# Second block's attention as one stream with its key and query tiles inside, compression in half the products

**Profile.** How to read it: one execution, slowest core, us unless ns; L and a number is a source line. 1 busy time by engine, 2 the same in 40 slices (tenths; PEclk the granted TensorE clock), 3 DMA queues, 4 the chain that set the end, 5 groups by cost and what they waited for, 6 DMA issues and landing times.

```text
span 3966.6 us, 54549 instructions
## 1 busy us (share of the span) xinstructions
PE 3498.2 (88%) x16728; PEld 2754.1 (69%) x16728; DVE 2471.5 (62%) x3716; ACT 1948.4 (49%) x3030; POOL 188.8 (5%) x235
## 2 busy tenths in 40 slices
PE   7899899988899899979966776999999796769996
PEld 5766678766666688768755565788887574558885
DVE  3677566533676566535555555899998426459996
ACT  3366433323366433324433223788887324448884
POOL 0000000000000000000000000111111000001110
PEclk9899999999899899989988887999999898879998
DMA  3211222222211122223200003999999220059994
GB/s 135 90 39 49 75 85 95 85 97 83 80 44 54 65 95 94 86 70 111 95 1 0 0 0 117 330 363 368 360 372 354 85 85 0 0 209 369 382 384 180
DMA packets 162217, 554.05 MB, mean 140 GB/s; under 512 B 28192, under 2 KB 28192, under 8 KB 160800
## 3 DMA queue, kind: packets, MB, share of 16 engines
q1 hardware_dynamic: 142560, 518.69, 36.2%
q0 software_dynamic: 16256, 16.84, 1.3%
q10 hardware_dynamic: 3264, 16.78, 1.1%
HBM read 555.35 MB, written 38.80 MB: 150 GB/s over the span
## 4 chain that ended last, share of the span: by engine, by line
PE 82%; DVE 8%; issue 4%; ACT 4%; DMA 1%; ACTq 0%; DVEq 0%; POOLq 0%; SPq 0%; POOL 0%
PE psum L595 22%; PE psum L597 21%; PE psum L596 21%; PE psum L638 2%; PE psum L832 2%; PE psum L707 2%; PE psum L740 2%; PE psum L952 1%; DVE arena L1912 1%; PE psum L722 1%; PE psum L1039 1%; PE psum L669 1%; PE psum L915 1%; DVE arena L2032 1%; PE psum L958 1%
## 5 line engine op out<-in xcount | busy, mean ns | idle before, releaser
L2197 DVE TENSOR_TENSOR ew_r<-arena,ehigh_r 128x1024 fp32r<-128x1024 f32 x648 | 750.2, 1220 | 17.1 <-ACT ehigh_r L1456 16.8
L595 PE MATMUL psum<-oab_r,highs 128*128 128x512 f32 x1648 | 675.8, 410 | 54.2 <-ACT oab_r L1111 17.5
L1597 DVE TENSOR_TENSOR ring_rounded<-ring,highs 128x1024 fp32r<-128x1024 f32 x302 | 368.6, 1222 | 478.3 <-ACT highs L1104 477.8
L597 PE MATMUL psum<-oab_r,ring_rounded 128*128 128x512 f32 x1648 | 655.3, 398 | 0.0
L1456 ACT ACTIVATE ehigh_r<-arena 128x1024 fp32r<-128x1024 f32 x648 | 631.9, 1053 | 26.5 <-DMA arena<-in_moe_w 14.1
L596 PE MATMUL psum<-h_r,highs 128*128 128x512 f32 x1296 | 512.0, 395 | 0.0
L1104 ACT ACTIVATE highs<-ring 128x1024 fp32r<-128x1024 f32 x302 | 318.1, 1055 | 344.8 <-PE psum L597 322.2
L595 PEld LDWEIGHTS psum<-oab_r,highs 128*128 128x128 f32 x1648 | 313.5, 190 | 161.3 <-DVE h_r L1612 38.3
L595 PE MATMUL psum<-ehigh_r,xT_high_r 128*128 128x512 f32 x864 | 352.4, 408 | 11.2 <-DVE xT_low_r L2201 6.3
L597 PEld LDWEIGHTS psum<-oab_r,ring_rounded 128*128 128x128 f32 x1648 | 312.5, 190 | 68.0
L597 PE MATMUL psum<-ehigh_r,xT_low_r 128*128 128x512 f32 x864 | 341.0, 395 | 0.0
(11 more groups left out here) (354 smaller groups left out, 5850.2 us busy)
## 6 DMA issues: line engine op xcount, KB each, us to landing
arena<-in_moe_w SPq DMA_DIRECT2D x648, 512.0 KB, 5.9
ring<-in_wstream SPq DMA_DIRECT2D x328, 512.0 KB, 3.3
rows_in_m<-arena ACTq DMA_DIRECT2D x4, 2048.0 KB, 9.6
arena<-rows_out_m ACTq DMA_DIRECT2D x8, 1024.0 KB, 8.2
x<-in_xT SPq DMA_DIRECT2D x1, 2048.0 KB, 11.1
result<-x SPq DMA_DIRECT2D x8, 256.0 KB, 2.1
const<-in_const SPq DMA_DIRECT2D x1, 1048.5 KB, 5.1
arena<-rows_in_m,arena POOLq DMA_INDIRECT x58, 6.8
```

Source lines behind the costliest of these rows:

```text
L595: pe.matmul(acc, lhs[0], rhs[0], start=start, stop=False)
L597: return pe.matmul(acc, lhs[1], rhs[0], start=False, stop=stop)
L1597: dve.tensor_tensor(ring_r[:, c % R, :], ring[:, c % R, :], highs[:, c % HIGHS, :].bitcast(F32), ALU.subtract).then_inc(weights_split, seq ...
L2197: TT(ew_r[p], ew[:, p, :], ehigh_r[p].bitcast(F32), ALU.subtract).then_inc(expert_split[mi], 1)
```

**Starting point.**

| what | value |
|---|---|
| median of 3 runs | 3969.2 us (3969.05 to 3970.65) |
| profiled execution | 3968.43 us, span 3966.6 us |
| TensorE busy | 3498.2 us, 88% of the span |
| VectorE busy | 2471.5 us, 62% |
| ScalarE busy | 1948.4 us, 49% |
| mean granted TensorE clock | 0.931 |
| chain that ended last | PE 82%, DVE 8%, ACT 4%, issue 4%, DMA 1% |

**Reference program.**

```python
# first block, each of two layers: compression of keys and of values
blocks = jnp.concatenate([chunks[:, j:j + nc] for j in range(ratio)], axis=2) + pos_emb[None, None, :, None, :]
flat = blocks.transpose(0, 1, 3, 2, 4).reshape(b, nc, g, CMP_LEN * d)     # 31 x 2 rows of 32 * 64
hid = jax.nn.gelu(flat @ w1 + b1, approximate=True)
# first block, each layer: the feed-forward part
return (jax.nn.gelu(a, approximate=True) * val) @ w_down                 # 2816 -> 1024
# second block, second layer: differential attention, 8 heads, two score maps of 64 features each
keys, vals = split(x @ kv_w);  q = x @ w_q
s = einsum('sbhqd,sbhkd->sbhqk', q_blk, keys) * scale                    # s = 0, 1
p = softmax(where(mask, s, -inf));  a = p[0] - lam * p[1]
o = einsum('bhqk,bhkv->bhqv', a, vals)
o = rms_norm_2(o, subln_w) * (1.0 - lam_init);  return o @ w_out
```

**Modification.** In the second block's attention the value slots come first, then the key and query tiles of three heads; the other ten tiles are cut into 80 steps of three products each, which stand between the pairs of heads computed earlier: four steps in each of the first 8 pairs, three in each of the next 16, none in the last 8. The loop becomes one unrolled stream of 32 pairs. The scores take 64 features of keys and queries as they are, with no padded copy; the values are read in place. Each head's square is taken inside the stream, and the tail has no meetings. In the first block the compression takes two steps of 64 features in one product of 128 rows, 16 products in place of 32, two ring slots in place of four, and no zeros are written. Seven high and low parts of the down projection's input are made ahead of the last four up tiles, and its meeting goes. The order of the weights in the ring follows.

```diff
...
-S_LAYER = [13, 4, 8, 16, 8, 8, 2 * PAIRS, PAIRS]
+S_LAYER = [13, 4, 4, 16, 8, 8, 2 * PAIRS, PAIRS]
...
-        blocks = [v[:, 0:2 * NC * 32].rearrange("p (l g c) -> p l g c", l=32, g=2)
+        blocks = [v[:, 0:2 * NC * 16].rearrange("p (l g c) -> p l g c", l=16, g=2)
...
+        spare_r = rounded("spare_r", big[:, PAIRS * T:29 * T].rearrange("p (a t) -> p a t", t=T))
+        EARLY = 29 - PAIRS
+
+        def g_high(k):
+            k %= EARLY + 8
+            return spare_r[:, k, :] if k < EARLY else oab8_r[:, k - EARLY, :]
...
+        NU = 8 * NT
+        FIRST_HEADS = 3
+        QK_TILES = [(dst, hd) for hd in range(8) for dst in (kda, qda)]
+        FILL = [4 if u < 8 else 3 for u in range(24)] + [0] * 8
+        FILL_DONE = {}
+        for _u in range(NU):
+            for _i in range(sum(FILL[:_u]), sum(FILL[:_u + 1])):
+                if _i % KD == KD - 1:
+                    FILL_DONE.setdefault(_u, []).append(_i // KD)
+        SUMS = [(0, 0), (1, 1), (2, 5), (3, 7), (4, 2), (5, 3), (6, 4), (7, 6)]
...
+                    for s in range(2):
                         w = slot().rearrange("p (l c) -> p l c", c=P)
                         for i in range(8):
-                            l = 8 * s + i
+                            two = 8 * s + i
                             mm = pe.matmul(psum[:, kv, 0:2 * NC], w[:, i, :],
-                                           blocks[kv][:, l, :, :].rearrange("p g c -> p (g c)"),
-                                           start=(l == 0), stop=(l == 31))
-                        mm.then_inc(slot_used, seq.step(f"cmp.u{kv}" if s == 3 else None, ch="slot"))
+                                           blocks[kv][:, two, :, :].rearrange("p g c -> p (g c)"),
+                                           start=(two == 0), stop=(two == 15))
+                        mm.then_inc(slot_used, seq.step(f"cmp.u{kv}" if s else None, ch="slot"))
...
-                meet("down")
+
 
                 for k in range(PAIRS):
                     w = [v.rearrange("p (k c) -> p k c", c=P) for v in weights()]
                     pe.wait_ge(dve_done, seq.at(f"down.lo{k}"))
-                    for c in range(KD):
-                        mm = product(psum[:, c, :], [v[:, c, :] for v in w],
-                                     [oab8_r[:, k % 8, :], g_r[:, k, :]],
+                    for c in (range(KD) if k else (4, 5, 6, 7, 0, 1, 2, 3)):
+                        if k == 0 and c == 0:
+                            pe.wait_ge(act_done, seq.at("up2.d3"))
+                        mm = product(psum[:, c, :], [v[:, c, :] for v in w], [g_high(k), g_r[:, k, :]],
                                      k == 0, k == PAIRS - 1)
...
-            for r in range(8):
-                tile("kda", r, (sq3_r, oda_r), first="xda")
-            pe.wait_ge(act_done, seq.at("kda.d7"))
-            token_major("vda0", (sq3_r, oda_r), 512)
-            token_major("vda1", (sq3_r, oda_r), 512, (4, 5, 6, 7))
-            pe.wait_ge(act_done, seq.at("vda.out"))
-            for r in range(8):
-                tile("qda", r, (sq3_r, oda_r))
-            with seq.loop("da", 4) as j:
-                pe.wait_ge(act_done, seq.at("da.q"))
-                pe.wait_ge(dve_done, seq.at("da.v"))
-
...
-            meet("dan")
-            for hd in range(8):
-                pe.wait_ge(act_done, seq.at(f"dan.sq{hd}"))
-                pe.matmul(psum[:, hd, :], ones, sq3[:, hd, :], start=True, stop=True) \
-                    .then_inc(pe_done, seq.step(f"dan.ss{hd}"))
-            pe.wait_ge(dve_done, seq.at("dan.o"))
-            meet("wo2")
+            x_parts = (sq3_r, xlow3_r)
+            token_major("vda0", x_parts, 512, first="xda")
+            token_major("vda1", x_parts, 512, (4, 5, 6, 7))
+            bank_of = [0, 1, 2, 3, 5, 7]
+            for r in range(2 * FIRST_HEADS):
+                if r == 0:
+                    pe.wait_ge(act_done, seq.at("vda0.out"))
+                if r == 4:
+                    pe.wait_ge(act_done, seq.at("vda1.out"))
+                w = [v.rearrange("p (k c) -> p k c", c=P) for v in weights()]
+                for k in range(KD):
+                    mm = product(psum[:, bank_of[r], :], [v[:, k, :] for v in w], [v[:, k, :] for v in x_parts],
+                                 k == 0, k == KD - 1)
+                mm.then_inc(slot_used, seq.step(f"qk.t{r}", ch="slot"))
+            fill_weights = []
+
+            def fill_step(i):
+                n, k = i // KD, i % KD
+                if k == 0:
+                    pe.wait_ge(act_done, seq.at(f"qk.d{2 * FIRST_HEADS + n - 2}"))
+                    fill_weights[:] = [v.rearrange("p (k c) -> p k c", c=P) for v in weights()]
+                mm = product(psum[:, (5, 7)[n % 2], :], [v[:, k, :] for v in fill_weights],
+                             [v[:, k, :] for v in x_parts], k == 0, k == KD - 1)
+                if k == KD - 1:
+                    mm.then_inc(slot_used, seq.step(f"qk.t{2 * FIRST_HEADS + n}", ch="slot"))
+
+            def scores2(u):
+                hd_, qt = u // 4, u % 4
+                if qt == 0:
+                    pe.wait_ge(act_done, seq.at(f"qk.d{2 * hd_ + 1}"))
+                if u >= 2:
+                    pe.wait_ge(act_done, seq.at(f"a{u - 2}.e"))
+                for s_ in range(2):
+                    dims = slice(HD * s_, HD * s_ + HD)
+                    pe.matmul(psum[:, 2 * (u % 2) + s_, 0:(qt + 1) * P], qda[dims, hd_, qt * P:(qt + 1) * P],
+                              kda[dims, hd_, 0:(qt + 1) * P], start=True, stop=True) \
+                        .then_inc(pe_done, seq.step(f"a{u}.S"))
+
+            def turn2(u):
+                pe.wait_ge(dve_done, seq.at(f"a{u}.p"))
+                if u:
+                    pe.wait_ge(act_done, seq.at(f"a{u - 1}.t"))
+                for i in range(u % 4 + 1):
+                    mm = pe.transpose(psum[:, 4, i * P:(i + 1) * P], pda[:, 2 * (u % 3), i * P:(i + 1) * P], ident)
+                mm.then_inc(pe_done, seq.step(f"a{u}.T"))
+
+            def weigh2(u):
+                hd_, qt = u // 4, u % 4
+                pe.wait_ge(act_done, seq.at(f"a{u}.t"))
+                if qt == 0 and hd_:
+                    pe.wait_ge(act_done, seq.at(f"dan.in{hd_ - 1}"))
+                for i in range(qt + 1):
+                    mm = pe.matmul(psum[:, 6, qt * P:(qt + 1) * P], vda[:, i, hd_ * P:(hd_ + 1) * P],
+                                   ptd[:, u % 2, i * P:(i + 1) * P], start=(i == 0), stop=(i == qt))
+                mm.then_inc(pe_done, seq.step(f"a{u}.o"))
+
+            def sums_of(which):
+                for hd_, bank in which:
+                    pe.wait_ge(act_done, seq.at(f"dan.sq{hd_}"))
+                    pe.matmul(psum[:, bank, :], ones, osq[:, hd_, :], start=True, stop=True) \
+                        .then_inc(pe_done, seq.step(f"dan.ss{hd_}"))
+
+            scores2(0)
+            scores2(1)
+            done = 0
+            for u in range(NU):
+                if u + 2 < NU:
+                    scores2(u + 2)
+                steps = list(range(done, done + FILL[u]))
+                done += FILL[u]
+                for i in steps[:-1]:
+                    fill_step(i)
+                turn2(u)
+                for i in steps[-1:]:
+                    fill_step(i)
+                if u:
+                    weigh2(u - 1)
+            sums_of(SUMS[:4])
+            weigh2(NU - 1)
+            sums_of(SUMS[4:])
...
+                def high_g(k):
+                    act.activation(g_high(k), g_ff[:, k, :], ACT.Copy) \
+                        .then_inc(act_done, seq.step(f"down.hi{k}"))
+
                 act.wait_ge(dve_done, seq.at("up.v7"))
+                for k in range(EARLY):
+                    high_g(k)
                 up_pairs("up2", 4, None)
-                meet("down")
-
-                def high_g(k):
-                    act.activation(oab8_r[:, k % 8, :], g_ff[:, k, :], ACT.Copy) \
-                        .then_inc(act_done, seq.step(f"down.hi{k}"))
-
-                for k in range(8):
+                for k in range(EARLY, EARLY + 8):
                     high_g(k)
+                act.wait_ge(dve_done, seq.at("down.g"))
                 for k in range(PAIRS):
                     if k + HIGHS < PAIRS:
                         cast_weights()
-                    if k + 8 < PAIRS:
+                    if k + EARLY + 8 < PAIRS:
                         act.wait_ge(slot_used, seq.at(f"down.t{k}"))
-                        high_g(k + 8)
+                        high_g(k + EARLY + 8)
...
+            def exps2(u):
+                w = (u % 4 + 1) * P
+                act.wait_ge(dve_done, seq.at(f"a{u}.m"))
+                if u >= 3:
+                    act.wait_ge(pe_done, seq.at(f"a{u - 3}.T"))
+                c = dcols[:, u % 4, :]
+                for s_ in range(2):
+                    act.activation(pda[:, 2 * (u % 3) + s_, 0:w], psum[:, 2 * (u % 2) + s_, 0:w], ACT.Exp,
```

(191 more changed lines are left out.)

15 lines of the change are left out of this document (6 added, 9 removed).

**Predicted.** The prediction took TensorE's order of work, or its waits, to set the time in all three changed places. Gains of 63 us (attention), 17 (compression) and 12 (down projection), 92 off 3969, gave about 3876 us, range 3848 to 3908.

**Effect.** The edit saved 2.4% of the run time.

The changed kernel takes 3873.9 us, the median of four runs (3872.1 to 3875.1); the kernel before, timed beside it, takes 3969.4 us. The ratio is 0.9759 with a 95% interval of 0.9747 to 0.977: 95.5 us less. The profiled execution took 3874.0 us with a span of 3872.2 us.

The account below looks back on a forecast made before the run.

Parts of the forecast that it names:

- the second block's attention: From first key product to output projection, 292 us before: forecast sum 229 us, a gain of 63.
- TensorE bounds the 24 pairs that carry products: Second block's attention: TensorE expected to set the pace there, as in the first block's mixed attention, where it is 98.5% busy.
- The price of 110 us: First 24 of 32 pairs: 56 us for ten tiles plus 54 us of the pairs' own clock-scaled work.
- The last eight pairs: End of the second block's stream: they keep the old pace without the loop's restarts, about 26 us.
- The tail: After the second block's pairs: loses the squares and two meetings, from 20.6 us to about 12 us.
- The compression: Half the products and no zero fill give 8.5 us per layer, value blocks still waiting for VectorE: 17 us.
- The down projection: Early high parts close the idle 6.79 us and slow start, 8 us per layer; up tiles cost 2 us: 12 us both layers.
- The strongest way to the other side: Products ahead of transposes lengthen each pair's chain from 4 to 8.5 us; kernel near 3995 us; chance of slower 0.03.

**Why the prediction was right.**

Forecast were 3876 us (3848 to 3908) and measured were 3873.9 us. The forecast gain of 92 us was the sum of three: 63 us in the second block's attention, 17 us in the compression, 12 us at the down projection. Measured were 95.5 us.

**The main cause** is the second block's attention: with that part of the change alone the kernel took 3904.4 us, 65.5 us less than before, out of 95.5 us. It has two parts. With all key and query tiles put back ahead of the stream of pairs (one head and 128 queries each) the kernel took 3898.5 us, so standing ten tiles between the pairs is worth 24.7 us; the other 41 us come from the attention's new form, with nothing inside it. Of those, 12.2 us are the three restarts of the old loop: with the stream stopped after every eighth pair, but without the loop's copies, the kernel took 3910.7 us, that much more than 3898.5 us (13.5 us more in the trace). 8.4 us are the shorter tail (20.6 to 12.2 us in the traces). 9.2 us are the way to the first score (144.8 to 135.6 us with all tiles still ahead): TensorE waited 3.2, 0.7 and 4.8 us there for copies before and does not wait after. The last 9.7 us lie between the stopped stream (117.1 us) and the old loop (126.8 us) and were not tried alone. By the traces they are 4.4 us more of transposes that wait for VectorE, 4.0 us more busy time of TensorE and 1.1 us more of scores that wait; which of them the loop's copies of queries and values cause stays open.

**TensorE bounds the 24 pairs that carry products.** Right: it is busy for 99.85 of 104.3 us, with one wait of 4.4 us at the stream's start, which the forecast did not price. The price of 110 us was 6 us too high all the same. It scaled the busy time of the old loop by its clock, which left in that loop's padded scores of 128 rows; put back into the changed kernel they lengthen the 24 pairs by 3.6 us. The rest of the error was not traced. The last eight pairs were priced at 26 us and took 29.1 us: the transposes wait 6.7 us for VectorE there, where no products cover it, and the granted clock is 0.82. That the errors nearly cancel (229 us forecast for the whole stretch, 225.9 measured) is in part luck.

**The prediction's sum held although its account of the gain was incomplete.** It put the gain of the pairs down to products that fill TensorE's idle time, and named the loop's restarts only for the last eight pairs, without a price. The measured parts are 24.7 us for the filling and 41 us for the rest. And filling is not all that the products do: of their worth in the traces (25.5 us), 13.1 us are idle time and 12.4 us are shorter busy time, with a granted clock of 0.97 in the pairs that carry products and 0.77 in a stream without any. The total came out because it was made from the length of the stretches, start to end, and not from the sum of what each edit saves.

**The unpadded scores** were not priced, and are worth little: with scores of 128 rows in the changed kernel it took 3877.1 us, 3.2 us more, though their busy time rose from 26.9 to 41.9 us; with all tiles ahead of the stream as well, 3897.4 us against 3898.5 us, no difference.

**The tail** was priced at 12 us and took 12.2 us.

**The compression** was priced at 17 us. It was not run alone. The traces show 8.1 us in each layer (32.35 to 24.25 us and 32.36 to 24.27 us), 16.2 us; by subtraction of the other two parts from the whole, 95.5 - 65.5 - 10.1, it is 20 us. At the end of the second layer the traces have the changed kernel 27.6 us ahead and the kernel with the down projection's part alone 10.1 us, which leaves 17.5 us; the other two or three are within the spread of the runs (the interval of the down projection's run is some 4 us to either side). The product count halved as expected, and the wait for VectorE's value blocks stayed (4.70 and 5.20 us). The second half, at a granted clock of 0.50 before and after, took half as long (13.91 and 7.09 us); the first fell only from 7.35 to 5.56 us, because its clock fell from 1.00 to 0.65, which the forecast did not say.

**The down projection** was priced at 8 us a layer less 2 us for up tiles that wait: 12 us for both. Alone it took 3959.5 us, 10.1 us less. Both halves of the step are in the trace: the wait of 6.8 us is gone, and TensorE now waits 2.2 us for weights, 1.6 us of it in the up tiles.

**The strongest way to the other side**, products in TensorE's order that lengthen each pair's chain to 8.5 us, did not come about: the 24 pairs took 104.3 us, 4.35 us each, and after the wait at the start TensorE waited for no other engine in them. VectorE was busy for 74.5 of those 104.3 us and ScalarE for 57.0 us.

**What to carry to other kernels.**

A chain of small steps across engines leaves TensorE idle in gaps; independent products put there in small pieces cost less than they do ahead of it, here 30 us for 55 us of work, and by the traces about half of that saving was shorter busy time at a higher granted clock, not idle time filled. But look at the chain itself first: draining and refilling its pipeline after every eighth step cost 12.2 us, half of the 24.7 us that the filling gained, and an unbroken stream needs no extra work to fill it with. Price a stage from its start to its end, not by busy time: a form of the scores with 15 us less busy time gained 3 us.

**What the runs showed of the hardware.**

Two score products that use different halves of the 128 rows take less time than two that use all rows, but gain less than two to one. In one head of each kernel, the stretch from a pair's first score into the next dense product took 1.40 us with 64 rows and 1.95 us with 128 rows for 512 keys, and 0.75 and 0.69 us for 128 keys: no gain for the shortest scores. The scores' busy time fell from 41.9 us to 26.9 us, a factor of 1.56. The Trainium skill, TensorE: Matmul & The Clock Gate, section Part 3: Packing small matmuls — row/col tiling, says that matmuls in distinct row groups run concurrently; the trace agrees for the longer scores (1.40 against 1.95 us). The Trainium skill, TensorEngine Tiling (Array Packing), section Key Properties, says that changing the tiling mode drains TensorE, which would fit the short scores' missing gain; no run here separates such a drain from other costs.

In the stream without products the granted clock was lower where the scores were of 64 rows: 0.77 of full speed with 64-row scores and 0.95 with 128-row scores, with TensorE's busy time about the same (79.28 us of 103.6 us and 76.02 us of 100.2 us); with products between the pairs both forms had 0.97. These are one profile each, and that of the 128-row scores is the shortest of its kernel's runs (3893.3 us, median 3897.4 us); the old loop had 128-row scores, too, and 0.83. Why the two forms differ was not tried.
